# The conv branch's first column group moved into the last attention head

**Trace summary.** One profiled execution on the slowest core, in us unless ns is written; L12 is line 12 of the kernel. 1 busy time (PEld: TensorE's weight loads), 2 busy tenths in 40 slices (PEclk: granted clock), 3 DMA queues, 4 the chain that ended last, 5 costly groups with the idle time before them and its releaser, 6 DMA issues.

```text
span 2714.0 us, 56208 instructions; the slowest of 8 cores (2706.8 to 2714.0 us)
## 1 busy us (share of the span) xinstructions
PE 2619.5 (97%) x19920; PEld 1681.5 (62%) x20018; DVE 1189.3 (44%) x2048; ACT 950.4 (35%) x1715; POOL 478.5 (18%) x1355
## 2 busy tenths in 40 slices
PE   4999799999999999999999999999999999999999
PEld 1445476776777766666666666666646655655664
DVE  3672555455455553222122112246625644653662
ACT  4663366666666667111111112332202211210220
POOL 1000144344443444000000000000010010011000
PEclk9999899999999999999999999999999999999999
DMA  8853001001010010343343436634453444444438
GB/s 193 176 125 63 15 12 21 12 12 22 12 21 12 12 27 18 60 74 63 70 82 71 76 73 145 135 65 75 77 86 63 78 75 73 78 74 74 78 69 188
DMA packets 57144, 187.08 MB, mean 69 GB/s; under 512 B 6448, under 2 KB 6448, under 8 KB 55856
## 3 DMA queue, kind: packets, MB, share of 16 engines
q0 software_dynamic: 47088, 150.26, 32.3%
q1 hardware_dynamic: 9792, 33.22, 3.7%
HBM read 325.31 MB, written 8.39 MB: 123 GB/s over the span
## 4 chain that ended last, share of the span: by engine, by line
PE 92%; DVE 2%; issue 2%; ACT 2%; DMA 1%; POOL 1%; SPq 0%; DVEq 0%; ACTq 0%; POOLq 0%
PE pw L852 17%; PE pw L794 8%; PE ps L808 6%; PE ps L852 6%; PE ps L872 6%; PE pw L872 6%; PE ps L685 5%; PE pw L663 4%; PE pw L664 4%; PE pw L827 3%; PE ps L617 3%; PE pw L516 3%; PE pw L775 2%; PE ps L775 2%; PE ps L603 2%; PE pw L603 2%
## 5 line engine op out<-in xcount | busy, mean ns | idle before, releaser
L1057 ACT ACTIVATE arena<-pw,arena 128x390 bf16<-128x390 f32 (+3 forms) x864 | 421.4, 541 | 219.1 <-PE pw L664 213.4
L852 PE MATMUL pw<-arena 128*128 128x390 bf16 x2816 | 472.7, 328 | 0.0
L1487 POOL DMA_DIRECT2D arena<-wall x294 | 156.8, 536 | 1619.2 <-PE ps L852 575.2
L852 PEld LDWEIGHTS pw<-arena 128*128 128x128 bf16 x2816 | 273.3, 97 | 187.8
L1134 ACT ACTIVATE arena<-arena 128x1024 f32<-128x1024 f32 x88 | 109.3, 1242 | 631.1 <-DVE arena L1439 631.1
L1497 POOL TENSOR_TENSOR arena<-arena 128x128 bf16<-128x128 bf16 x512 | 216.9, 424 | 452.4 <-ACT arena L1057 451.0
L664 PE MATMUL pw<-arena 128*128 128x390 bf16 (+3 forms) x863 | 254.7, 306 | 2.1 <-issue 0.2
L663 PE MATMUL pw<-arena 128*128 128x260 bf16 (+5 forms) x832 | 245.4, 302 | 10.3 <-ACT arena L1057 9.3
L794 PE MATMUL pw<-arena 128*128 128x390 bf16 (+1 forms) x1536 | 230.0, 311 | 2.3 <-DVE arena L1395 2.2
L685 PE MATMUL ps<-arena 128*128 128x129 bf16 x2304 | 214.5, 220 | 4.5 <-POOL arena L1497 3.6
L794 PEld LDWEIGHTS pw<-arena 128*128 128x128 bf16 x1536 | 150.3, 98 | 79.9 <-issue 5.1
(11 more groups left out here) (204 smaller groups left out, 3600.0 us busy)
## 6 DMA issues: line engine op xcount, KB each, us to landing
arena<-wall POOLq DMA_DIRECT2D x182, 512.0 KB, 6.3
arena<-wall POOLq DMA_DIRECT2D x64, 352.0 KB, 4.4
arena<-xk POOLq DMA_DIRECT2D x32, 512.0 KB, 12.3
arena<-xres SPq DMA_DIRECT2D x16, 520.0 KB, 29.0
arena<-xo SPq DMA_DIRECT2D x8, 1024.0 KB, 5.0
arena<-wall POOLq DMA_DIRECT2D x32, 256.0 KB, 4.7
outT<-arena SPq DMA_DIRECT2D x15, 512.0 KB, 6.3
arena<-wall POOLq DMA_DIRECT2D x16, 384.0 KB, 5.1
```

Of the source, the lines that this page charges most:

```text
L852: ins = e.matmul(PS[p][:, 0:n], lhsT=wx[:, k, :], rhs=u2[:, k, off:off + n], start=k == 0, stop=k == 15)
L1057: e.activation(out=PT[pt][:, c0:c1], in_=PS[b][:, 0:c1 - c0], func=AF.Exp, scale=rkh[hb][:, kb:kb + 1]).then_inc(a_exp.sem, a_exp.up("c", ...
L1487: e.dma_start(out=ring[:, s, 0:k * n], in_=wall[WOFF[b]:WOFF[b + 1]].rearrange("(p f) -> p f", p=128)).then_inc(ld_w[s].sem, ld_w[s].up(b, ...
```

**Timings so far.**

| what | value |
|---|---|
| median of 3 runs | 2718.3 us |
| the profiled execution's own time | 2715.58 us |
| its span (slowest core) | 2714.0 us |
| spans of the 8 cores | 2706.8 to 2714.0 us |
| TensorE busy | 2619.5 us (97%) |
| VectorE / ScalarE / GpSimd busy | 1189.3 / 950.4 / 478.5 us |
| conv branch, first tile | 1089.47 us from the span's start |

**Reference program.**

```python
u = rmsnorm(h, ln1_g[l])
z = u @ w_in[l]
zb, zc, zv, q_lat, kv_lat, k_rope, gates = jnp.split(z, IN_SPLIT_IDX, axis=-1)
...
# mixer A: short gated convolution (1024 channels: 8 column groups of 128)
y_conv = (zb * causal_dwconv3(zc * zv, conv_w[l])) @ w_conv_out[l]
# mixer B: multi-head latent attention (16 heads)
...
y_mla = causal_block_attention(q, k, v) @ w_mla_out[l]
h = h + (gate_a * y_conv + gate_b * y_mla) @ w_o[l]
# channel mixer follows
```

**Change tried.** The nine tiles of column group 0 are laid into steps 2, 5, 8 (V), 12, 16, 19 (C) and 22, 24, 27 (B) of the last head, with their evictions on ScalarE and VectorE at the same steps; the taps of group 0 stay behind the attention. The buffers of the conv branch that these tiles need (cv, zvs, zbs) already lie where the latents cT were; yc, sga and sgb move to the place of the query latents qn, and mt1 and mt2 to that of the rotary key, both of which are read until later. Groups 1 to 7 follow the attention without the wait for VectorE's and ScalarE's last work; banks are taken in rotation, each with a wait for its own last reader.

```diff
+LAST_TILES = {2: ("v", 0), 5: ("v", 1), 8: ("v", 2), 12: ("c", 0), 16: ("c", 1), 19: ("c", 2), 22: ("b", 0),
+              24: ("b", 1), 27: ("b", 2)}
...
+    assert a <= A_KROPE
+    mt1 = V(A_KROPE, [512], F32)
+    mt2 = V(A_KROPE + 2048, [512], F32)
+    a = A_SCR
     yc = V(a, [NQ], F32)
...
                     elif h + 1 < NH:
                         pe_unit(e, h + 1, UNITS[u])
+                if h == NH - 1 and kb in LAST_TILES:
+                    pe_conv_tile(e, 0, *LAST_TILES[kb], pbank(e))
                 pe_pv(e, h, kb)
         pe_turn(e, NH - 1, "Z")
         pe_halo_sums(e, NH - 1)
...
+    def pe_conv_tile(e, i, kind, t, p):
+        wx = wblock(e, ("z" + kind, i))
+        bank_of["z", i, kind, t] = p
+        freed[p] = (d_cv if kind == "c" else a_cv, (kind, i, t))
+        off, n = QT[t] if kind == "b" else UT[t]
+        for k in range(16):
+            if kind == "b":
+                ins = e.matmul(slots(PS[p][:, 0:n], BQ), lhsT=wx[:, k, :], rhs=u130(k, t), start=k == 0, stop=k == 15)
+            else:
+                ins = e.matmul(PS[p][:, 0:n], lhsT=wx[:, k, :], rhs=u_own[:, k, off:off + n], start=k == 0, stop=k == 15)
+        ins.then_inc(p_cv.sem, p_cv.up(kind, i, t))
+        if t == 2:
+            wback(("z" + kind, i), p_cv)
+
     def pe_conv(e):
-        e.wait_ge(d_ev.sem, d_ev.at("end"))
-        e.wait_ge(a_exp.sem, a_exp.at("end"))
-        back = {}
-        for i in range(8):
...
+        pbanks["of"] = [0, 1, 2, 3, 4, 5, 6, 7]
+        for i in range(1, 8):
             for kind in "vcb":
...
+                    pe_conv_tile(e, i, kind, t, pbank(e))
...
                     if u not in ("T", "H") and h + 1 < NH:
                         act_unit(e, h + 1, UNITS[u])
+                if h == NH - 1 and kb in LAST_TILES and LAST_TILES[kb][0] != "c":
+                    act_conv_tile(e, 0, *LAST_TILES[kb])
         a_exp.also("end")
...
     def act_conv(e):
-        e.wait_ge(d_ev.sem, d_ev.at("end"))
-        e.wait_ge(p_prj.sem, p_prj.at("end"))
-        for i in range(8):
+        for i in range(1, 8):
...
                         dve_unit(e, h + 1, UNITS[u])
+                if h == NH - 1 and kb in LAST_TILES and LAST_TILES[kb][0] == "c":
+                    dve_conv_tile(e, 0, LAST_TILES[kb][1])
                 if kb in GRP_AT:
                     dve_evac(e, h, GRP_AT[kb])
...
     def dve_conv(e):
         e.wait_ge(p_prj.sem, p_prj.at("end"))
-        for i in range(8):
...
+        dve_conv_taps(e, 0)
+        for i in range(1, 8):
             for t in range(3):
...
+                dve_conv_tile(e, i, t)
+            dve_conv_taps(e, i)
         d_cv.also("end")
```

More of the change, by code:

```diff
@@ L418, in build_program @@
     a += NQ * 4
-    mt1 = V(a, [512], F32)
-    mt2 = V(a + 2048, [512], F32)
-    a += 4096
     assert a <= A_ATT
@@ L751, in pe_attention @@
         p_pv.also("end")
-    def pe_conv(e):
-        e.wait_ge(d_ev.sem, d_ev.at("end"))
-        e.wait_ge(a_exp.sem, a_exp.at("end"))
-        back = {}
-        for i in range(8):
-            u = 0
+    def pe_conv_tile(e, i, kind, t, p):
[11 more added lines that the diff above has]
+            wback(("z" + kind, i), p_cv)
+    def pe_conv(e):
+        pbanks["of"] = [0, 1, 2, 3, 4, 5, 6, 7]
+        for i in range(1, 8):
             for kind in "vcb":
-                wx = wblock(e, ("z" + kind, i))
                 for t in range(3):
[L762 to L779, removed]
+                    pe_conv_tile(e, i, kind, t, pbank(e))
+        for p in range(8):
+            s, key = freed[p]
             e.wait_ge(s.sem, s.at(*key))
@@ L1076, in act_attention, with act_conv_tile @@
                         act_unit(e, h + 1, UNITS[u])
+                if h == NH - 1 and kb in LAST_TILES and LAST_TILES[kb][0] != "c":
+                    act_conv_tile(e, 0, *LAST_TILES[kb])
         a_exp.also("end")
+    def act_conv_tile(e, i, kind, t):
+        if i and t == 0:
+            e.wait_ge(d_cv.sem, d_cv.at("c", i - 1, 2) if kind == "v" else d_cv.at("g", i - 1))
+        off, n = QT[t] if kind == "b" else UT[t]
+        p = bank_of["z", i, kind, t]
+        e.wait_ge(p_cv.sem, p_cv.at(kind, i, t))
+        out = zbs if kind == "b" else zvs
+        e.activation(out=out[:, off:off + n], in_=PS[p][:, 0:n], func=AF.Copy).then_inc(a_cv.sem, a_cv.up(kind, i, t))
     def act_conv(e):
-        e.wait_ge(d_ev.sem, d_ev.at("end"))
-        e.wait_ge(p_prj.sem, p_prj.at("end"))
-        for i in range(8):
+        for i in range(1, 8):
             for kind in "vb":
-                if i:
-                    e.wait_ge(d_cv.sem, d_cv.at("c", i - 1, 2) if kind == "v" else d_cv.at("g", i - 1))
                 for t in range(3):
[L1087 to L1092, removed]
+                    act_conv_tile(e, i, kind, t)
     def act_gates(e):
@@ L1372, in dve_attention, with dve_conv_tile, dve_conv_taps @@
         d_ev.also("end")
+    def dve_conv_tile(e, i, t):
+        off, n = UT[t]
+        p = bank_of["z", i, "c", t]
+        if i and t == 0:
+            e.wait_ge(d_cv.sem, d_cv.at("y0", i - 1))
+        e.wait_ge(p_cv.sem, p_cv.at("c", i, t))
+        e.wait_ge(a_cv.sem, a_cv.at("v", i, t))
+        e.tensor_tensor(out=cv[:, off:off + n], in0=PS[p][:, 0:n], in1=zvs[:, off:off + n], op=ALU.mult).then_inc(
+            d_cv.sem, d_cv.up("c", i, t))
+    def dve_conv_taps(e, i):
+        e.wait_ge(d_cv.sem, d_cv.at("c", i, 2))
+        e.tensor_scalar(out=yc3, in0=cv3[:, :, 2:BH], scalar1=C("convw", 3 * i + 2), scalar2=None,
+                        op0=ALU.mult).then_inc(d_cv.sem, d_cv.up("y2", i))
+        for tap in (1, 0):
+            e.wait_ge(d_cv.sem, d_cv.at("y%d" % (tap + 1), i))
+            e.scalar_tensor_tensor(out=yc3, in0=cv3[:, :, tap:BH - 2 + tap], scalar=C("convw", 3 * i + tap), in1=yc3,
+                                   op0=ALU.mult, op1=ALU.add).then_inc(d_cv.sem, d_cv.up("y%d" % tap, i))
+        e.wait_ge(d_cv.sem, d_cv.at("y0", i))
+        e.wait_ge(a_cv.sem, a_cv.at("b", i, 2))
+        e.tensor_tensor(out=gconvT[:, i, :], in0=yc, in1=zbs, op=ALU.mult).then_inc(d_cv.sem, d_cv.up("g", i))
+        e.wait_ge(d_cv.sem, d_cv.at("g", i))
@@ L1374, in dve_conv @@
     def dve_conv(e):
         e.wait_ge(p_prj.sem, p_prj.at("end"))
-        for i in range(8):
-            if i:
-                e.wait_ge(d_cv.sem, d_cv.at("y0", i - 1))
+        dve_conv_taps(e, 0)
+        for i in range(1, 8):
             for t in range(3):
[L1380 to L1396, removed]
```

**Predicted.** In the last head's second half TensorE was taken to wait for ScalarE's exponentials and GpSimd's masks. Terms: 8.2 + 2.9 + 2.4 = 13.5 us, less 3 us, 10.5 us gained: 2708 us, range 2702 to 2715.

**After the run.** The edit hardly moved the run time (-0.31%).

| | before | after |
|---|---|---|
| median, 8 runs each | 2717.24 us | 2708.51 us |
| ratio of the runs | | 0.9969, 95% interval 0.9958 to 0.9979 |
| span of the profiled execution, slowest core | 2714.0 us (core 4) | 2707.5 us (core 7) |
| last head: first score to last value product | 36.6 us | 55.3 us |
| last value product to the first conv tile behind the head | 4.6 us | 2.5 us |

The kernel became 8.7 us faster, 0.31%.

A forecast was written before the change was run, and what follows sets the result against it.

The forecast's parts named there:

- Idle time in the head filled: Last head: TensorE idles 8.2 us between first and last value product; group 0 fills it, less 3 us not filled.
- Each tile holds back the exponentials behind its eviction, so that the waits come back after it: Last head: strongest way to end slower, about 2722 us together with group 1 waiting for weights; slower had chance 0.02.
- The second half: Behind the last head: group 1 stands waiting for its c block, part of the slower case of about 2722 us.
- The border: Last value product to group 0, 4.4 us: TensorE then waits only for division and turn, about 2 us, saving 2.4 us.
- The clock: Group 0 behind the head took 24.3 us, needs 21.4 us; the clock, fallen to 0.65, would hold, returning 2.9 us.
- Idle time counted from 1053.6 us: Last head: 31.5 us from first value product (1053.6) to last (1085.1), TensorE working 23.3 us and idle 8.2 us.

**Why the prediction was right in its total and wrong in its terms.**

The forecast was 2708 us and a gain of 10.5 us; measured were 2708.5 us and 8.7 us. Below, the border is the stretch from the last value product of the last head to the first conv tile behind it. The main cause of the gain lies between the last head's first score and the gates' first matmul, where the kernel became 6.1 us shorter: the tiles hid 2.7 us of their own time in the head, the border shrank by 2.2 us, and the low clock behind it cost 1.2 us less. Each half was run alone: with the tiles in the head and the border's old waits put back (for VectorE's last outputs and ScalarE's last exponentials), this stretch was 3.5 us shorter (kernel 2713.6 us against 2717.1 before); with the border changed and no tile in the head, 2.4 us (2713.2 us).

From the gates to the end it took another 1.8 us less, most of it a clock that did not fall there, which the forecast did not name. This part is luck, and the forecast came nearer through it: its terms said 5.2 us for the head, 2.4 for the border and 2.9 for the clock, and got 2.7, 2.2 and 1.2. These stages are means of the eight cores in one execution of each kernel; they make 7.9 us, and 0.8 us is not placed. The time ahead of the last head is left out, since it differs by up to 6 us between the cores of one kernel.

- **Idle time in the head filled (said: 8.2 us, less 3 us for what stays idle): mis-sized, 2.7 us.** The tiles need 21.4 us and the head grew from 36.6 to 55.3 us, by 18.7. The idle time was there: with the same tiles laid five matmuls at a time into every step the head took 48.8 us, so that 9.2 of the 21.4 us were hidden, and the kernel took 2700.6 us (some 1.2 us of the 9.2 were hidden in the last four steps, which the tiles of the change do not reach). What failed is the step from idle time to filled time. Scores run at most three steps ahead. When TensorE works through a tile of up to 2.7 us in one piece, ScalarE finishes the steps it has and then stands idle for up to 2.9 us, and GpSimd for up to 3.5 us; two steps behind the tile TensorE then waits for the next exponential and mask. The tiles moved the idle time to the other engines, and those gave it back.
- **"Each tile holds back the exponentials behind its eviction, so that the waits come back after it" (said as the strongest way to end slower, 2722 us).** That the waits come back behind a tile is what the runs showed, but it took part of the gain and no more, and the tile itself holds the exponentials back, not its eviction. The second half, the next column group standing without its C weights, did not come: its first 96 matmuls run on without a wait. The copies that the change adds to ScalarE are not to blame: with VectorE making them the head took 55.1 us.
- **The border (said: 2.4 us saved): right.** It took 4.6 us before and 2.5 us after. TensorE still waits 1.09 us for the division and 0.55 us for a bank that the last turn still held.
- **The clock (said: it holds, 2.9 us back): wrong.** It fell to its lower level after as well, for a shorter time: the first 48 matmuls behind the border took 8.57 us where 7.16 us is the full pace, 1.4 us lost against some 2.6 us before (a mean of the cores; on one of the eight it was 1.4 us before as well). The forecast looked at the border alone; the head in front of it, in its last steps, is sparse too, and GpSimd's last mask left TensorE idle for 0.96 us just ahead of it. Only with the tiles in pieces of five matmuls, which fill those last steps and leave 1.7 us at the border, did the clock stay at 1.00; which of the two keeps it up was not separated.
- **Idle time counted from 1053.6 us.** That row was the rest of the second step's products; the head's first products began at 1051.41 us. Since all 144 products were counted, the same sum from there leaves 10.4 us idle in place of 8.2, so that what was filled falls still further short of what was there.

TensorE's busy time could not have warned of any of this. The head's windows, before (core 4), after (core 7) and with the tiles in pieces (core 7); stretch, us, then busy us (instructions) of TensorE, weight loads, VectorE, ScalarE and GpSimd, granted clock, DMA share, GB/s:

```profile
1048.20:1085.10 36.90, 33.81 (x308) 22.43 (x307) 5.92 (x15) 27.57 (x58) 19.67 (x69) 1.00 0.16 30
```

```profile
1049.30:1104.80 55.50, 51.58 (x453) 34.19 (x449) 7.50 (x18) 29.44 (x64) 19.89 (x69) 1.00 0.11 21
```

```profile
1048.20:1097.20 49.00, 48.15 (x453) 34.29 (x450) 7.49 (x18) 29.60 (x63) 20.99 (x71) 1.00 0.15 23
```

Before, TensorE counts as busy for 33.81 of 36.90 us, and still 9.2 us of matmuls went into that head for nothing. Counted from the starts of its matmuls at their full pace (0.056 us for 129 columns, 0.165 us for 390), an estimate from the timelines, TensorE was free for some 11 us of the head before, 8 us after and under 2 us with the pieces, all of the last ahead of the first piece. The Trainium skill, page "Perfetto Trace Analysis", section "Identifying the Most-Contended Engine", says that the busy share of matmuls is no good measure of the room left on TensorE, because they are pipelined, and names instead the arithmetic done as a share of the peak, and the weight loads' share. The trace agrees on the busy share, by the 9.2 us that went in beside 92% busy; weight loads were busy for 22.43 of 36.90 us before (61%), 34.19 of 55.50 after (62%) and 34.29 of 49.00 with the pieces (70%).

**What to carry to other kernels.**

A stage that waits for a chain of other engines can take in work of a stage that TensorE limits, but the size of the pieces decides: while a piece runs, the chain lives on what was laid ahead, and a piece that outlasts this stops the chain, so that the wait comes back behind it. Here 16 matmuls at once (1.8 to 2.7 us) hid 2.7 us in all, and the same matmuls five to a step (0.8 us or less) hid 9.2 us; sizes between were not tried. Count the free time of TensorE from its matmuls' pace rather than from its busy share. Look at the last steps ahead of a border as well as at the border's wait: here the clock held only where those steps were filled and the wait was shorter too.

**What was not expected of the hardware.**

The clock at the next border, from the conv branch to the gates, went the other way with the change, though nothing there was changed. The gates' matmuls (line L794; duration in ns as minimum, median, maximum), core 7, before and after:

```profile
L794 PE MATMUL pw<-arena x1536: 274/328/533, 1260.1 to 1646.2; 128*128 128x390 bf16 x128, 128*128 128x260 bf16 x64
```

```profile
L794 PE MATMUL pw<-arena x1536: 274/328/329, 1260.4 to 1645.2; 128*128 128x390 bf16 x128, 128*128 128x260 bf16 x64
```

TensorE's idle time in front of the gates was 2.19 us in both. Matmuls at half pace (533 ns) stand there, and the first 96 take 26.4 us in place of 24.7, on 7 of 8 cores before and on all 8 with the old waits put back, on none after and none with the border change alone, on one with the pieces and on two with the copies on VectorE; this is one execution of each kernel. So they stand on 15 of 16 cores where the old waits at the border ahead of the conv branch are in, and on 3 of 32 where they are out. The idle time in front of a stage does not by itself tell whether the clock falls there, and it can flip with a change upstream; gates to end took 1448.0 us before and with the old waits, and 1446.2 us after (means of 8 cores). What decides it was not tried.
